# Even tokens on eight cores: 768 owned tokens a core, 512 extra tokens for the state, and one FFN pass over the weights

## What was changed

The 6144 tokens are dealt in 24 pieces of 256, three a core. Cores 0 to 3 own half a sample (512 tokens) and one prompt; cores 4 to 7 own three prompts. Each core holds NT = 1280 columns: first 512 extra tokens (NE), whose output isn't kept, then 768 owned ones (NO). On cores 0 to 3 the extra tokens are the other half of the sample; the forward lane runs through them only to bring the state to the owned half. Cores 0 and 2 get their sample and prompt turned round in time, with forward and backward gates and states swapped by the host, so that the program is the same. A head still has 8 slots of two lanes: lane 0 walks tiles 0 to 7 forwards, lane 1 walks 8, 9 forwards, then 7, 6, 5, 4, 9, 8 backwards. In the first four slots of a head lane 0 computes no output (`lanes_out`). k and v are projected for 1280 tokens, q and the gate for 768, in parts of 512, 512 and 256; a part of 256 is 16 matmuls of 256 columns, done 8 at a time.

In the last stage the owned tokens are a part of 512 and a part of 256, each with its own modulation. The output projection runs for part 0 and then for part 1. w1 runs for part 0 alone in its first 8 blocks, which are fetched again for part 1; each later block of w1 and nearly each block of w2 is fetched once and used for 16 matmuls of 512 and 16 of 256 columns. w2 is summed in two halves (first half copied to FT, second half added), five PSUM banks rotate where three did, and the final scaling of part 0 is issued by VectorE after the last evacuation. The ring of five buffers stays. The diff, cut to its core:

```diff
-NT = 1024
-NTILE = 8
+NT = 1280
+NE = 512
+NO = NT - NE
+NTILE = NT // 128
...
+LANE = [[0, 1, 2, 3, 4, 5, 6, 7], [8, 9, 7, 6, 5, 4, 9, 8]]
...
+def parts(kind):
+
+    return [(512, 1024), (1024, 1280)] if kind in ('q', 'g', 'bq', 'bo0', 'bo1') else [(0, 512), (512, 1024), (1024, 1280)]
+
+
+def in_row(kinds, h):
+
+    g, at = [], 0
+    for kind in kinds:
+        for p, (c0, c1) in enumerate(parts(kind)):
+            g.append((at // 8, at % 8, 'f%d' % (len(g) % 2), (kind, h, p)))
+            at += (c1 - c0) // 128
+    return g
...
-        for s, kind in enumerate(('q', 'k', 'v', 'g')):
-            g += [(s, 0, 'f0', (kind, h, 0)), (s, 4, 'f1', (kind, h, 1))]
-        g += [(4, 6, 'f1', ('nq', h, 0)), (4, 7, 'f2', ('nq', h, 1)),
-              (5, 4, 'f1', ('nk', h, 0)), (5, 5, 'f2', ('nk', h, 1)), (6, 1, 'f1', ('tv', h, 0)), (6, 4, 'f1', ('tk', h, 0))]
+        g += in_row(('k', 'q', 'v', 'g'), h)
+        g += [(4, 6, 'f1', ('nk', h, 0)), (4, 7, 'f2', ('nk', h, 1)), (5, 1, 'f1', ('nk', h, 2)),
+              (5, 6, 'f1', ('nq', h, 0)), (5, 7, 'f2', ('nq', h, 1)),
...
+def last_uses():
+    w = [('out', c, 0, (0,)) for c in range(16)] + [('out', c, 0, (1,)) for c in range(16)]
+    w += [('w1', c, 0, (0,)) for c in range(8)]
+    for c in range(8, 32):
+        w.append(('w1', c, 0, (0, 1)))
+        if c % 3 == 1:
+            w.append(('w1', c // 3 - 3, 0, (1,)))
+    w += [('w2', c, q, (0, 1)) for c in range(16) for q in (1, 0)]
+    w += [('w1', c, 0, (0, 1)) for c in range(32, 64)]
+    w += [('w2', c, q, (0, 1)) for c in range(14) for q in (2, 3)]
+    return w + [('w2', c, q, (p,)) for p in (0, 1) for c in (14, 15) for q in (2, 3)]
+
...
-    X1 = sbs("x1", [128, KC, NT], F32)
-    H2 = sbs("h2", [128, KC, NH], BF16)
-    RV = sbs("rv", [128, NH], F32)
-    SQT = [sbs("sqt%d" % i, [128, NH], BF16) for i in range(2)]
-    RL = [sbs("rl%d" % i, [128, NH], F32) for i in range(2)]
-    FT = sbs("ft", [128, KC, NH], F32)
-    scopes.append([])
-    MIX1 = sbs("mix1", [128, KC, NH], F32)
+    X1 = sbs("x1", [128, KC, NO], F32)
+    FT = sbs("ft", [128, KC, NO], F32)
+    RTB = sbs("rtb", [128, 32, NO], BF16)
+    RV = [sbs("rv%d" % p, [128, HLEN[p]], F32) for p in range(2)]
+    SQT = [sbs("sqt%d" % i, [128, 512], BF16) for i in range(2)]
+    RL = [sbs("rl%d" % i, [128, 512], F32) for i in range(2)]
+    RLH = [sbs("rlh%d" % i, [128, 512], F32) for i in range(2)]
     close_scope()
-    RTB = sbs("rtb", [128, 32, NH], BF16)
-    close_scope()
-    MIX = [FT, MIX1]
-
-    def RT(c):
-        return yT[:, c // 2, c % 2 * 512:c % 2 * 512 + 512] if c < 32 else RTB[:, c - 32, :]
...
-        return (m % 8, 7 - m % 8)
-
-    def both(t, ts):
-
-        return t[:, ts[0]::ts[1] - ts[0], :] if ts[1] > ts[0] else t[:, ts[0]::ts[1] - ts[0], :][:, 0:2, :]
+        return (LANE[0][m % 8], LANE[1][m % 8])
+
+    def dirs(m):
+
+        return (0, 0 if m % 8 < 2 else 1)
+
+    def lanes_out(m):
+
+        return (1,) if m % 8 < 4 else (0, 1)
+
+    def outs(d, c):
+
+        return c if d == 1 else 8 * (c // 16) + max(0, c % 16 - 8)
+
+    def own(t, k=1):
+
+        return slice((t - 4) * 128, (t - 4 + k) * 128)
+
+    def opart(p):
+        return slice(HOFF[p], HOFF[p] + HLEN[p])
 
     def evacuated(e, g):
 
...
-            e.matmul(PS['j'][:], ONESB[:], SQX[kc % 2][:, 512:1024], start=kc == 0, stop=kc == 15).then_inc(sem('nx'), 1)
+            e.matmul(PS['j'][:], ONESB[:], SQX[kc % 2][:, 512:1024], start=kc == 0, stop=kc == 15)
+            e.matmul(PS['f0'][:, 0:256], ONESB[:], SQX[kc % 2][:, 1024:1280], start=kc == 0, stop=kc == 15).then_inc(sem('nx'), 1)
...
-                    for kc in range(4 * (u - u0), 4 * (u - u0) + 4):
-                        ins = e.matmul(PS[bank][:], wb(i)[:, kc, :], hT[:, kc, tk], start=kc == 0, stop=kc == 15)
-                    if u == u0 + 3:
+                    per = 16 // steps_of(g)
+                    for kc in range(per * k, per * k + per):
...
+                        if d in lanes_out(m):
+                            e.matmul(PSD[d][:, 128:256], QG[m % 3][:, d, :], SAb[d][:], start=True, stop=False)
...
-                        e.tensor_copy(OO[d][po, ts[d], :], PSD[d][po, 128:256]).then_inc(sem('sd%d' % d), 1)
+                                ins = e.tensor_scalar(SA[d][:], STG[q % 2][:, d, :], par(P_FLG), None, ALU.mult)
+                        if d in lanes_out(m):
+                            ins = e.tensor_copy(OO[dd][po, ts[d] - 4, :], PSD[d][po, 128:256])
...
+        slot = {}
+        seen = {}
+        for n0, (kind, c, q, ps) in enumerate(LUSE):
+            key = (kind, 4 * c + q if kind == 'w2' else c)
+            if kind == 'w2' and c >= 14 and ps == (1,):
+                i = slot[key]
+            else:
+                seen[key] = seen.get(key, -1) + 1
+                i = slot[key] = WI[key + (seen[key],)]
+                e.wait_ge(sem('w%d' % (i % NR)), 16 * (i // NR + 1))
+            if n0 == 32:
                 e.wait_ge(sem('h2'), 16)
-            block('w1', c, 0)
-            if 1 <= c <= 16:
-                if c == 1:
-                    e.wait_ge(sem('rvd'), 1)
-                e.wait_ge(sem('sq_o'), 16 + c)
-                norm_part('k', c - 1)
-            if 22 <= c <= 37:
-                if c == 22:
+            if (kind, c) == ('w1', 8):
+                e.wait_ge(sem('h2'), 32)
+            first = kind != 'w2' or q in (1, 2)
+            last = kind != 'w2' or q in (0, 3)
+            for p in ps:
+                g = (kind, c, q // 2, p)
+                j, before = GRP[g]
+                if first and before > 0:
+                    e.wait_ge(sem('e%d' % j), before)
+                if kind == 'w2' and c == 0:
+                    e.wait_ge(sem('rt'), need_rt(16 * q, p))
+                for kc in range(16):
+                    rhs = RTB[:, 16 * (q % 2) + kc, opart(p)] if kind == 'w2' else yT[:, kc, opart(p)]
+                    ins = e.matmul(PS[BK[j]][:, 0:HLEN[p]], wb(i)[:, kc, :], rhs, start=first and kc == 0, stop=last and kc == 15)
...
+        def w2_evac(c, hs, p):
+            g = ('w2', c, hs, p)
+            dst = FT[:, c, opart(p)]
+            e.wait_ge(sem('w_done'), LASTN[g])
+            if hs == 0:
+                e.tensor_copy(dst, bank(g)).then_inc(sem('e%d' % GRP[g][0]), 1)
+            else:
+                e.tensor_tensor(dst, dst, bank(g), ALU.add).then_inc(sem('e%d' % GRP[g][0]), 1)
...
+                w2_evac(c, 0, p)
+        for n1 in range(64, 128):
+            squares(n1)
+        for n0 in sorted(FNORM):
+            for c, p in FNORM[n0]:
+                w2_evac(c, 1, p)
+                if (c, p) == (15, 1):
+                    e.wait_ge(sem('rvf'), 5)
         for c in range(16):
-            evac(FT[:, c, :], ('w2', c, 1))
+            last_part(c, 0)
         e.wait_ge(sem('rvf'), 6)
         for c in range(16):
             last_part(c, 1)
...
-PROMPT_SEQS = {2: [0, 1, 2], 3: [3, 4, 5], 4: [6, 7, 8], 5: [9, 10, 11], 6: [12, 13], 7: [14, 15]}
+
+PROMPT_SEQS = [[0], [1], [2], [3], [4, 5, 6], [7, 8, 9], [10, 11, 12], [13, 14, 15]]
```

More of the change, by code:

```diff
@@ L412, in pe_first @@
             for kc in range(16):
-                ins = e.matmul(PS[ADAB[i // 8]][:, i % 8:i % 8 + 1], wb(i)[:, kc, :], sT[:, kc:kc + 1], start=kc == 0, stop=kc == 15)
+                ins = e.matmul(PS[ADAB[i // 8]][:, i % 8 * 2:i % 8 * 2 + 2], wb(i)[:, kc, :], sT[:, kc, :], start=kc == 0, stop=kc == 15)
             ins.then_inc(sem('w_done'), 1)
@@ L502, in pe_gates @@
             e.wait_ge(sem('xd'), 1)
-            e.matmul(PS['k'][:, 0:32], ONE8[:, 0:128], XD[:].rearrange("r a s -> r (a s)"), start=True, stop=True
+            e.wait_ge(sem('fm'), 3)
+            e.matmul(PS['k'][:, 0:40], ONE8[:, 0:128], XD[:].rearrange("r a s -> r (a s)"), start=True, stop=True
                      ).then_inc(sem('g_em'), 1)
@@ L586, in dve_gates @@
             e.wait_ge(sem('one8'), 1)
-            for q in range(4):
+            for q in range(5):
                 k = slice(256 * q, 256 * q + 256)
@@ L741, in pe_fill @@
             bank = FBANK[g]
-            tk = slice(half * 512, half * 512 + 512)
             if kind in ('nq', 'nk'):
@@ L745, in pe_fill @@
                     e.wait_ge(sem(bank + '_fr'), FPOS[g])
-                e.wait_ge(sem('sq'), 2 * h + (1 if kind == 'nq' else 2))
-                e.matmul(PS[bank][:], ONESB[:], SQ[:, tk], start=True, stop=True).then_inc(sem(bank + '_ps'), 1)
+                e.wait_ge(sem('sq'), 2 * h + (1 if kind == 'nk' else 2))
+                c0, c1 = parts(kind[1])[half]
+                o = 0 if kind == 'nk' else NE
+                e.matmul(PS[bank][:, 0:c1 - c0], ONESB[:], sqb(h)[:, c0 - o:c1 - o], start=True, stop=True).then_inc(sem(bank + '_ps'), 1)
             elif kind in ('tk', 'tv'):
@@ L755, in pe_fill @@
                 pb = PS[bank][:].bitcast(BF16)
-                for t in range(NTILE):
```

(155 more changed lines are left out.)

954 lines of the change are left out of this document (490 added, 464 removed).

## What the kernel has to compute

```python
h = rmsnorm(x) * (1 + scale1) + shift1        # scale, shift, gate come from cond @ w_ada
proj = h @ w_in                               # q,k,v,g of 8 DeltaNet heads; q,k,v,o of 4 mLSTM heads
# each head: chunked scan forward and backward in time, the two outputs summed.
# prompts start from a zero state and return their final states,
# samples start from given states, forward at token 0, backward at token 1023
oa_f, sa_f = gated_delta_chunked(q, k, v, g[:, :, 0], beta[:, :, 0], s0[:, 0])
oa_b, sa_b = gated_delta_chunked(flip(q), flip(k), flip(v), flip(g[:, :, 1]), flip(beta[:, :, 1]), s0[:, 1])
mix = concat(heads) @ w_out
x = x + gate1 * rmsnorm(mix)
h = rmsnorm(x) * (1 + scale2) + shift2
y = x + gate2 * rmsnorm(square(relu(h @ w1)) @ w2)
```

## Baseline

| | |
|---|---|
| time before, median of 3 | 2646.01 us (2645.64 to 2648.36) |
| the profiled execution, its own time | 2661.12 us |
| span of its slowest core (core 2) | 2659.6 us, mean granted clock 0.833 |
| spans of the eight cores | 2635.1 to 2659.6 us |
| TensorE matmul busy | 2225.0 us (84%) x12370 |
| VectorE / ScalarE / GpSimd busy | 1222.8 / 931.7 / 461.8 us |
| blocks of w_out, of w1 and w2 | 32 and 256, 512.0 KB each as written |

### One profiled run, no edit

The page is one execution under the profiler, slowest core; times in us unless marked ns, Lnnn a source line. Parts: engine busy times, 40 slices in busy tenths (PEclk is TensorE's granted clock), DMA queues, the critical chain, the costliest instruction groups (busy, mean ns, idle before and its releaser), DMA issues.

```text
span 2659.6 us, 39215 instructions; the slowest of 8 cores (2635.1 to 2659.6 us)
## 1 busy us (share of the span) xinstructions
PE 2225.0 (84%) x12370; PEld 1197.3 (45%) x12370; DVE 1222.8 (46%) x3201; ACT 931.7 (35%) x2104; POOL 461.8 (17%) x784
## 2 busy tenths in 40 slices
PE   2168878787878787898989559999999999999995
PEld 1135646464646464655333214444444444444442
DVE  3146575657565657565777863525110014120003
ACT  2136465646464646454443421322111111110000
POOL 1113222222222222222000001111111111111110
PEclk8578595859585959596898559999999999999987
DMA  8953435363535353544332119899999999999984
GB/s 215 167 99 54 85 54 85 53 84 55 84 53 84 54 84 55 85 67 81 66 64 48 33 52 204 154 143 145 153 152 150 150 151 194 164 154 152 150 135 105
DMA packets 126802, 287.01 MB, mean 108 GB/s; under 512 B 11504, under 2 KB 59888, under 8 KB 126608
## 3 DMA queue, kind: packets, MB, share of 16 engines
q0 software_dynamic: 63504, 230.91, 54.8%
q1 hardware_dynamic: 63104, 53.61, 9.8%
HBM read 498.43 MB, written 16.92 MB: 194 GB/s over the span
## 4 chain that ended last, share of the span: by engine, by line
PE 64%; DVE 14%; DMA 9%; issue 7%; ACT 5%; DVEq 0%; POOL 0%; SPq 0%; ACTq 0%; POOLq 0%
PE ps_f L1415 36%; PE ps_f L720 9%; PE ps_i L857 4%; DMA wb<-w_ada 3%; PE ps_j L869 3%; PE ps_i L861 2%; DVE oo L1156 2%; DMA x<-xT 2%; PE ps_s L821 2%; PE ps_s L820 1%; DVE sa L1143 1%; DMA wb<-w_out 1%; DMA bc<-scr_fm 1%; DMA wb<-w 1%; ACT cqp L925 1%
## 5 line engine op out<-in xcount | busy, mean ns | idle before, releaser
L720 PE MATMUL ps_f<-hT,wb 128*128 128x512 bf16 x1792 | 463.5, 398 | 1.2 <-DMA wb<-w_in 1.2
L1415 PE MATMUL ps_f<-h,wb 128*128 128x512 bf16 x2048 | 451.8, 381 | 7.8 <-ACT h L1489 4.9
L1415 PE MATMUL ps_f<-yT,wb 128*128 128x512 bf16 x1536 | 349.1, 385 | 3.5 <-DMA wb<-w_out 2.1
L1415 PEld LDWEIGHTS ps_f<-h,wb 128*128 128x128 bf16 x2048 | 200.2, 98 | 253.8 <-issue 16.5
L925 ACT ACTIVATE cqp<-ps_i 128x512 fp32r<-128x512 f32 (+1 forms) x320 | 176.5, 551 | 343.3 <-PE ps_i L861 322.0
L1397 POOL DMA_DIRECT2D wb<-w x256 | 135.1, 528 | 784.8 <-PE ps_f L1415 773.0
L1537 DVE COPY ft<-ps_f 128x512 f32<-128x512 f32 x48 | 33.2, 692 | 478.8 <-PE ps_f L1415 478.8
L1415 PEld LDWEIGHTS ps_f<-yT,wb 128*128 128x128 bf16 x1536 | 151.6, 99 | 192.4 <-issue 30.6
L720 PEld LDWEIGHTS ps_f<-hT,wb 128*128 128x128 bf16 x1792 | 162.3, 102 | 160.9 <-issue 27.4
L1415 PE MATMUL ps_f<-rtb,wb 128*128 128x512 bf16 x1024 | 233.8, 388 | 0.0
L1479 ACT ACTIVATE sqt<-ft 128x512 bf16<-128x512 f32 x48 | 30.2, 630 | 492.5 <-DVE ft L1537 492.5
(11 more groups left out here) (279 smaller groups left out, 3471.6 us busy)
## 6 DMA issues: line engine op xcount, KB each, us to landing
wb<-w POOLq DMA_DIRECT2D x256, 512.0 KB, 6.9
wb<-w_ada POOLq DMA_DIRECT2D x96, 512.0 KB, 8.5
wb<-w_in POOLq DMA_DIRECT2D x56, 512.0 KB, 7.1
bc<-scr_fm SPq DMA_DIRECT2D x128, 128.0 KB, 8.6
wb<-w_out POOLq DMA_DIRECT2D x32, 512.0 KB, 12.9
x<-xT SPq DMA_DIRECT2D x4, 2048.0 KB, 34.5
x<-xT SPq DMA_DIRECT2D x2, 4096.0 KB, 66.5
y<-ft SPq DMA_DIRECT2D x32, 256.0 KB, 4.6
```

Source lines behind the costliest of these rows:

```text
L720: ins = e.matmul(PS[bank][:], wb(i)[:, kc, :], hT[:, kc, tk], start=kc == 0, stop=kc == 15)
L1415: ins = e.matmul(PS[BK[j]][:], wb(i)[:, kc, :], rhs, start=kc == 0 and kq == 0, stop=kc == 15 and (kind != 'w2' or kq == 3))
```

## On the chip

The kernel now needs 7.8% less time.

The kernel after takes 2441.51 us (median of 4), the kernel before 2647.06 us (median of 4, 2645.64 to 2648.36); the ratio is 0.922, 95% interval 0.920 to 0.924. Three executions of the kernel after took 2439.92 to 2442.13 us, and the fourth, which had one die at a lower clock (2565.75 us), is left out of the ratio. The forecast was 2425 us, 2380 to 2475.

What follows compares the result with a forecast made beforehand. The prediction took TensorE to bound the last stage, with transfers just ahead. From 2646 us it took 234 for that stage, added 8 (end) and 13 (start), and took 8 (mixing): 2425 us, range 2380 to 2475.

Steps and rivals of the forecast that it cites:

- The bound: Last stage: TensorE bounds it, busy throughout from 1950 us on, while transfers keep just ahead at DMA share 0.89 to 0.94.
- The columns: Last stage: as many matmuls, half of them of 256 columns, so three quarters of the columns, 803 us.
- The base of that sum: Last stage before the change: taken from about 1560 us to the last evacuation at 2631 us, 1071 us.
- The transfer-bound stretch: Output projection of part 1: 3.1 us per block fetched against some 1.8 us of matmuls; 16 blocks add about 22 us.
- The gaps around the start of w1: Last stage: the two norm chains ahead of w1 leave some 12 us of gaps more.
- The start: Start of the kernel: grows by a quarter of its x transfer and of its 128 gate matmuls, about 13 us.
- The mixing stage: Mixing stage: output copy's wait, 91 us in all, goes in a quarter of cases, mostly taken back; 8 us less.
- The end: After the last norm: 16 products of 512 columns and 16 of 256 instead of 16 of 512, about 8 us more.
- The rival, weight loads not hidden behind 256 columns: Matmuls of 256 columns don't hide 98 ns weight loads: 226 us more, 45 in mixing, about 2696 us; slower 0.03.
- the single fetch: Last stage: 288 fetches become 168, with only the output projection of part 1 becoming bound by transfers.

## Review

### Why the prediction was right, and where its terms were off

The main cause first. The kernel became 205 us faster because the last stage, bounded by TensorE, has three quarters of the columns to stream, and because nearly each block of w1 and w2 now serves 768 columns, so that the transfers stay ahead of them: that stage went from 1031 to 819 us on core 5, and the other stages together gave back 6 us. Either alone gives much less: the cut in columns alone (the kernel before with 384 of each 512 columns, still 288 fetches) took 2525 us beside 2644; the second fetch taken away alone (at all the columns) took 2641 us beside 2644; the kernel after, which has both, took 2441.5 us beside 2647. And with w1 and w2 fetched once more for each part the kernel after took 2556 us. The reason is a race of two rates: a 512 KB block takes 3.1 us to fetch when the queue is never empty (171 GB/s), its 16 matmuls take 3.5 us at 512 columns, 2.6 at 384, 1.8 at 256 and 5.3 at 768. Before, TensorE was 0.4 us per block behind the transfers; with 384 columns it would be 0.5 us ahead of them, and waits; with 768 for each fetch it has 2.2 us to spare.

Point by point, by core 5 of both profiled executions (spans of 2645.0 and 2439.2 us, near the medians):

- **The bound.** The prediction said that TensorE bounds the last stage and that the transfers keep just ahead. With 128 fetches taken away and all columns kept the kernel took 2641 us beside 2644: right.
- **The columns.** It said three quarters of the stage's time. From the end of the first eight blocks of w1 to the last evacuation there are 184 units of 16 x 512 columns, which took 645 us, 3.51 us each; before, the 256 units of w1 and w2 took 904 us (from 1712.5 to 2616.6), 3.53 us each. So the rate per column is the same with matmuls of 256 columns among them: right. The quarter that went was work done twice: each of cores 2 to 7 held only two or three prompts of 256 (none held four) and filled its 1024 columns by computing one of them again. Cores 0 and 1 had 1024 columns of their own, and now share them.
- **The base of that sum, the first step that failed.** It took three quarters of 1071 us, from about 1560 us to the last evacuation at 2631 us on the slowest core. The output projection really starts at 1585 us; the 25 us ahead of it are the drain of the last heads. And 15 us of that core's stage were a lower granted clock at its end: between 2530 and the last evacuation it was 0.85 there, and the stretch took 101 us for 404 recorded matmuls, where core 5 took 86 us for 401 at 1.00. The base was 1031 us, and the saving from it 258, not 268: 10 us too much. The saving was taken off the median time, 2646 us, which is 13 us below that core's span, so such a stretch shouldn't have been in the base.
- **The transfer-bound stretch.** It allowed 22 us for the output projection of part 1 (16 blocks at 3.1 less 1.8 us make 21). The projection as a whole took 116 us where three quarters of the former 127 would be 95: 21 us more. TensorE's waits for w_out there come to 17.7 us for 1.8 before, so 16 of the 21 are the transfers: somewhat less than forecast. The other 5 aren't parted: the wait for the h of part 0 at its end was there before too (4.7 us for 4.9), and the 32 matmuls of the norms inside the projection are as many and as wide as before. Its window shows 16 fetches in 52 us at a DMA share of 1.03, and TensorE busy for 34 us of it.
- **The gaps around the start of w1, the second step that failed, and the largest.** It allowed 12 us for both norm chains (a chain is: squares on ScalarE, their sums on TensorE, the norm, the product). The eight blocks of w1 for part 0 alone were meant to cover the norm of part 1; they need 28 us and took 58 (1698 to 1756 us). The chain there, core 5:

```profile
1721.85 3.59 PE ps_f L1600 x16
1725.57 0.38 issue
1725.95 0.42 ACT sqt L1637
1726.87 0.42 ACT sqt L1637
1728.01 5.28 PE ps_f L1600 x16
```

  A block of w1 (3.6 us) is followed by squares on ScalarE, in an order that the program fixes for each engine: ScalarE gives four squares after it has emptied the block's bank, each into one of two buffers that the norm's matmul must have read, and TensorE can't go on to the next block until it has taken all four. So the chain of part 1 (squares, norm, product, squares, norm, h) runs in series with the blocks instead of beside them. The waits aren't the whole of it. The 128 matmuls of the eight blocks alone kept TensorE busy for 33.7 us, where 28 would do at the later rate, and the norm's 32 for 9.0:

```profile
1696.00:1755.00 59.00, 33.72 (x128) 13.28 (x128) 0.86 0.54 94
1696.00:1755.00 59.00, 8.98 (x32) 3.11 (x32) 0.86 0.54 94
```

  The granted clock was 0.86 over the 59 us, in which TensorE was idle for 17 us, and the second block above took 5.28 us. In all the stretch costs 30 us, and with the 5 not parted above 35, where 12 were allowed. Here the profile is all there is; no run took this chain away.
- **The start, +13 us.** It took a quarter more for the transfer of x and for the gate's matmuls; these two terms give 12 us, not 13. Measured +11.5, but not made up in that way: the last of the four transfers of x landed 7 us later (52.0 us after its issue for 44.8, a sixth more and not a quarter), the gate projection with its waits took 2.5 us more, and the norm's squares and what lies between took the last 2. Right in sum, and partly by luck.
- **The mixing stage, -8 us.** Measured -15. The prediction named the copy of the output for which each chunk's first matmul waits. The place bears out: with the outputs of lane 0 left out in half of the slots of seven heads (the copies, their matmuls and products), the kernel before took 27 us less, and that wait fell from 90 to 68 us (kernel after: 55). The net was put too small: the outputs left out are worth 27 to 31 us, more than the quarter of 91 us that the copy's wait alone would give, and what else the change does there takes some 10 to 16 us back.
- **The end, +8 us.** Measured +10: the scaling of both parts, 16 x 1.4 us and 16 x 0.85 us, follows the last evacuation on VectorE, where before it was 16 x 1.4 us; against these 14 us more, the last norm (3.5 us on the chain before) is now hidden behind the scaling of part 0.
- **The rival, weight loads not hidden behind 256 columns, 226 us and 45 more in the mixing stage (448 x 98 ns make 44).** It fell with the 3.51 us per 16 x 512 columns above: 3996 recorded matmuls and 3997 weight loads in 645 us, TensorE busy for 644 us at a granted clock of 1.00. The Trainium skill, page "TensorE: Matmul & The Clock Gate", section "Step-by-step: what each phase is for", says that the next weights load while the current matmul runs; the trace agrees down to 256 columns.

The sum was 2425 and the time 2441.5, 16.5 more: the wrong base (10 us), the gaps around w1's start (23 us) and the end (2 us) on one side; the transfer-bound stretch (6 us), the mixing stage (7 us), the start (1.5 us) and a last stretch that ran some 5 us faster than three quarters on the other. That makes 15.5. So the miss is smaller than its parts, since 35 us too low and 19.5 too high partly cancel; that much is luck, while the two large terms, the columns and the single fetch, came out as said.

### What to carry to other kernels

Before cutting columns in a stage bounded by TensorE, lay two numbers side by side for one weight block: the time to fetch it with the queue full, and the time of its matmuls after the cut. If they cross, the cut only pays down to the crossing, and the fetch has to serve more columns as well; tried alone, the cut then shows only part of its worth (119 us here) and the single fetch next to none (3 us). When a saving is read as a share of a stage, take the stage's ends from its own first and last instruction and from a core whose granted clock is that of the others. And when a norm chain is to hide behind blocks of matmuls, check that the in-order queues don't make each engine wait for the other once per block.

### What the runs showed of the hardware

- Fetches that write 512 KB of bf16 and read twice that in fp32, on all eight cores at once, ran at 3.1 us each: 171 GB/s written with the DMA share at 1.04, the same in two kernels (the one after with w1 and w2 fetched for each part, and the one before with 384 of each 512 columns). As read, that is an estimated 342 GB/s for a core. The Trainium skill, page "HBM Reference", section "Specifications (TRN2)", has about 358 GB/s effective for each core of a pair; the runs agree within 5%, if the bytes read are counted and not those written.
- TensorE with a weight load for every matmul of 256 or 512 columns kept 3.5 us for 16 x 512 columns for 645 us on end at a granted clock of 1.00.
- In one execution of the kernel before, two of the eight cores, 2 and 3, were granted 0.85 and 0.86 on average from 2530 us to the end of a stage that ran at 1.00 on the six others, with the same instructions. TensorE had been busy without a break on both (20.00 us of every 20 from 2500 to 2540 us) before the clock fell, as it had been on core 5, where it did not fall. It cost core 2 15 us; what brought it about isn't shown by these runs.
